# A decoder layer with retrieved experts: the last weights loaded behind the last gathered rows, the first queries in two halves

**Profile.** The page is one execution under the profiler, slowest core; times in us unless marked ns, Lnnn a source line. Parts: engine busy times, 40 slices in busy tenths (PEclk is TensorE's granted clock), DMA queues, the critical chain, the costliest instruction groups (busy, mean ns, idle before and its releaser), DMA issues.

```text
span 316.3 us, 4765 instructions; the slowest of 8 cores (313.3 to 316.3 us)
## 1 busy us (share of the span) xinstructions
PE 204.5 (65%) x1836; PEld 109.2 (35%) x1836; DVE 192.8 (61%) x534; ACT 78.3 (25%) x175; POOL 87.7 (28%) x79
## 2 busy tenths in 40 slices
PE   8999999999997940554316645045935333246985
PEld 3688786888554720111101412011400000002334
DVE  3475796710327878875888566986467454545462
ACT  3484317542114222101121212022420000000033
POOL 0000040500002763485205454123248433300000
PEclk9999999999999985555555755557775555556999
DMA  6999999999999999999999999999999999999940
GB/s 129 317 337 300 326 331 340 340 340 349 325 342 339 315 319 328 342 338 342 342 336 350 331 336 331 315 338 346 349 329 334 320 344 340 339 333 326 340 155 19
DMA packets 16150, 100.04 MB, mean 316 GB/s; under 512 B 2432, under 2 KB 3456, under 8 KB 4608
## 3 DMA queue, kind: packets, MB, share of 16 engines
q0 software_dynamic: 9504, 67.11, 63.2%
q1 hardware_dynamic: 6624, 32.63, 31.5%
HBM read 99.48 MB, written 0.26 MB: 315 GB/s over the span
## 4 chain that ended last, share of the span: by engine, by line
DMA 39%; DVE 11%; PE 9%; issue 5%; ACT 3%; POOL 2%; POOLq 0%; DVEq 0%; ACTq 0%
DMA w_raw<-uv,idx 28%; DMA w_raw<-uv,row_idx 11%; PE bank L264 5%; PE bank L1141 2%; POOL w_raw L1023 2%; DVE w_raw L1335 1%; DVE rows L1335 1%; DVE few_hit L1293 1%; ACT gelu L1214 1%; ACT L1182 1%; DVE diag L1343 1%; PE bank L1068 1%; POOL w_raw L1030 1%; PE bank L1077 1%; DVE top_i L1272 0%
## 5 line engine op out<-in xcount | busy, mean ns | idle before, releaser
L1141 PE MATMUL bank<-w_raw,diag 128*32 128x256 f32 x352 | 43.6, 584 | 83.5 <-DVE diag L1343 83.0
L1023 POOL DMA_INDIRECT w_raw<-uv,idx x42 | 50.2, 1195 | 73.3 <-PE bank L1141 61.3
L1335 DVE SCALAR_TENSOR_TENSOR w_raw<-w_raw,h 128x1024 f32<-128x1024 f32 x44 | 53.7, 1221 | 22.2 <-DMA w_raw<-uv,idx 21.6
L1141 PEld LDWEIGHTS bank<-w_raw,diag 128*32 128x32 f32 x352 | 8.6, 134 | 115.3 <-DVE diag L1343 114.2
L1214 ACT ACTIVATE gelu<-dots 128x1 f32<-128x1 f32 x64 | 13.0, 203 | 128.4 <-DVE w_raw L1335 87.8
L1343 DVE TENSOR_SCALAR diag<-fold,gelu,gate 128x32 f32<-128x32 f32 x64 | 25.3, 396 | 24.0 <-ACT gelu L1214 23.9
L1141 PE MATMUL bank<-rows,diag 128*32 128x256 f32 x160 | 19.1, 563 | 20.0 <-DVE diag L1343 20.0
L1335 DVE SCALAR_TENSOR_TENSOR rows<-rows,h 128x1024 f32<-128x1024 f32 x20 | 24.5, 1223 | 11.3 <-DMA rows<-uv,idx 11.3
L1023 POOL DMA_INDIRECT rows<-uv,idx x20 | 24.1, 1202 | 21.1 <-PE bank L1141 18.7
L482 PE MATMUL bank<-w_hi,hT 128*128 128x512 f32 x64 | 17.9, 391 | 0.2 <-ACT w_hi L183 0.2
L216 PE MATMUL bank<-w_hi,hT 128*128 128x512 f32 (+1 forms) x48 | 17.1, 370 | 0.1
(11 more groups left out here) (223 smaller groups left out, 327.6 us busy)
## 6 DMA issues: line engine op xcount, KB each, us to landing
w_raw<-wts SPq DMA_DIRECT2D x19, 1024.0 KB, 20.5
over_tokens<-wts SPq DMA_DIRECT2D x4, 1024.0 KB, 18.7
over_hi<-wts SPq DMA_DIRECT2D x2, 1024.0 KB, 15.6
space<-xT_win SPq DMA_DIRECT2D x2, 512.0 KB, 7.1
w_raw<-wts SPq DMA_DIRECT2D x2, 512.0 KB, 9.8
space<-xT_win SPq DMA_DIRECT2D x1, 1024.0 KB, 13.3
kq<-wts SPq DMA_DIRECT2D x1, 1024.0 KB, 10.4
over_lo<-wts SPq DMA_DIRECT2D x1, 1024.0 KB, 20.7
```

Of the source, the lines that this page charges most:

```text
L1023: pool.indirect_dma_start(rows[j % ROWS], None, uv, bass.IndirectOffsetOnAxis(idx[:, j:j + 1], 0))\
L1141: last = pe.matmul(Y[b][quarter(q), 0:QW], diag[j % 4][:, :], rows[j % ROWS][:, at:at + QW], start=first, stop=last_step)
L1335: dve.scalar_tensor_tensor(out=u, in0=u, scalar=1.0, in1=h2[j // BATCH_STEPS][:, :], op0=ALU.mult, op1=ALU.mult, accum_out=dots[:, j:j + 1 ...
```

**Old kernel.**

| | us |
|---|---|
| median of 3 runs (lowest to highest) | 319.03 (318.54 to 319.08) |
| profiled execution, its own time / span | 318.14 / 316.3 |
| DMA traffic, mean over the span | 100.04 MB, 316 GB/s |
| gathers (software queue) / loads and stores (hardware queue) | 67.11 MB / 32.63 MB |
| DMA traffic in the first 100 us (sum of the stretches) | 31.6 MB |
| share of DMA / DVE / PE in the chain that ended last | 39% / 11% / 9% |
| projection issued (into `kq`) | 67.35 |
| last query and gate weights issued | 81.57 to 84.5 |
| busy: PE 204.5, DVE 192.8, ACT 78.3, POOL 87.7 | |

**Computes.**

```python
h = rmsnorm(x, g_mix); rq, rk, rv, rg, sq, sk, sv = split(h @ w_in)
mixed = concatenate([retention(rq, rk, rv) * silu(rg), window_attention(sq, sk, sv)])
x = x + mixed @ w_out
h = rmsnorm(x, g_ffn)
q = h @ w_query                                   # 8 heads, 2 x 128 columns each
sc = q . sub_keys                                 # two lists of 128 scores for each head
expert, gate = best 16 of the sums of two lists, softmax of their scores
x = x + sum over 8 x 16 experts of gelu(h . emb_u[expert]) * gate * emb_v[expert]
gate = sigmoid(rmsnorm(x, g_ple) @ w_ple_gate)
x = x + gate * (p @ w_ple_proj)
```

**Change tried.** The embeddings `pT` and `U_PLE` are loaded by the second block, after both last v gathers have landed, instead of in the first block. Their products stand in the last batch's gate product, between its two pieces, into two banks of their own; the vector engine multiplies straight from there, and batch 0's output is finished in the tail, between the two pieces of batch 1. The first query product is made in two halves of 128 columns: the first in the first block, the second in the next block around the transpose of the first. Chunks 2 and 3 of batch 1's output product (of those left after the window part) come after the first scores; residual, square and root of batch 1 follow there. The gathers 0 to 3 go into new buffers rather than those of w_out, and gather 4 waits for that output product.

```diff
             sp.wait_ge(kw_done, TB - 1)
             sp.wait_ge(rkT_full, 1)
-            w.load(sp, U_PLE)
             for u in range(U_WQ + 3, U_PLE):
                 w.load(sp, u)
...
-            output(range(2), (1,))
-            pe.wait_ge(x1_done, 1)
-            turn_batch(pe, X1T, x1[:, 0, :], ident).then_inc(x1T_full, 1)
-            output(range(2, HC), (1,)).then_inc(output_full, 1)
+            output((0,), (1,))
+            pe.wait_ge(shared.x1_done, 1)
+            turn_batch(pe, X1T, x1[:, 0, :], ident).then_inc(shared.x1T_full, 1)
+            output((1,), (1,))
             for n in range(2 * QH):
                 pe.wait_ge(w.landed[U_WQ + n], 16)
-            pe.wait_ge(x1T_done, 1)
-            batch_product(pe, query_bank(psum, 0), ownT[:, :, batch(0)], query_unit(w, 0), range(HC), (0, KC - 1))
-            pe.wait_ge(sq2_done, BATCHES)
+            pe.wait_ge(shared.x1T_done, 1)
+            first_queries(pe, psum, w, ownT, 0, range(HC))
             pe.wait_ge(tables_made, 2)
+            mean_square_batch(pe, MS2, shared, 0)
+            first_queries(pe, psum, w, ownT, 0, range(HC, KC))
             pe.wait_ge(late_landed, ALL_LATE)
-            pe.matmul(MS2[:, 0:BATCHES], fold[:, :], sq2[:, :], start=True, stop=True).then_inc(ms2_full, 1)
-            batch_product(pe, query_bank(psum, 0), ownT[:, :, batch(0)], query_unit(w, 0), range(HC, KC), (0, KC - 1))
...
-        rows = w.free + [sb(f"rows{i}", [P, 2 * D])[:, :] for i in range(ROWS - len(w.free + w.free_late))] + w.free_late
+        fresh = [sb(f"rows{i}", [P, 2 * D])[:, :] for i in range(ROWS - len(w.free + w.free_late))]
+        rows = fresh + w.free + w.free_late
...
+        FINISHED = (1, 0, 2)
 
         @block.sync
         def _(sp):
-            for n, (b, i) in enumerate(pieces):
+            for i in range(LAST):
+                sp.wait_ge(last_v[i], 16)
+            w.load(sp, U_PLE)
+            sp.dma_start(shared.pT[:, :, :], p_t).then_inc(p_landed, 16)
+            for n, (b, i) in enumerate(pieces[f] for f in FINISHED):
...
                     last.then_inc(gate_full, 1)
+                    if (b, i) == (1, 0):
+                        embedding(1)
+                        embedding(0)
...
-            turn_first_queries()
-            first_scores()
+            first_queries(pe, psum, w, ownT, 1, range(HC))
+            turn_first(0)
+            first_queries(pe, psum, w, ownT, 1, range(HC, KC)).then_inc(panel_full, 1)
+            first_scores(0)
+            turn_first(1)
+            first_scores(1)
+            output_product(pe, psum, w, shared.mT, range(2, HC), 1).then_inc(shared.output_full, 1)
             copy(0)
-            turn_batch(pe, X1T, x1[:, 1, :], ident).then_inc(x1T_full, 1)
             for r in range(1, ROUNDS):
                 b, g = divmod(r, QH)
                 if r == QH:
-                    pe.wait_ge(x1T_done, 1)
+                    pe.wait_ge(shared.x1_done, BATCHES)
+                    turn_batch(pe, X1T, x1[:, 1, :], ident).then_inc(shared.x1T_full, 1)
+                    mean_square_batch(pe, MS2, shared, 1)
+                    pe.wait_ge(shared.x1T_done, BATCHES)
+                    pe.wait_ge(sc_read, 1)
...
-            def finish(b):
-
-                dve.wait_ge(emb_kept, b + 1)
-                for i, cols in enumerate(PIECES[b]):
-                    n = pieces.index((b, i)) + 1
-                    dve.wait_ge(sig_done, n)
-                    dve.tensor_tensor(sig[b][:, cols], sig[b][:, cols], emb[:, b, cols], ALU.mult).then_inc(mul_done, 1)
-                    dve.wait_ge(mul_done, n)
+            def finish():
+
+                for n, (b, i) in enumerate(pieces[f] for f in FINISHED):
+                    cols = PIECES[b][i]
+                    dve.wait_ge(emb_full, BATCHES - b)
+                    dve.wait_ge(sig_done, pieces.index((b, i)) + 1)
+                    dve.tensor_tensor(sig[b][:, cols], sig[b][:, cols], EMB[b][:, cols], ALU.mult).then_inc(mul_done, 1)
+                    dve.wait_ge(mul_done, n + 1)
                     dve.tensor_tensor(x2[:, b, cols], x2[:, b, cols], sig[b][:, cols], ALU.add).then_inc(out_done, 1)
```

More of the change, by code:

```diff
@@ L96, with __init__ @@
 class Shared:
-    def __init__(self, sb):
+    def __init__(self, sb, sem):
         self.ident, self.fold = sb("ident", [P, P]), sb("fold", [P, P])
@@ L107, in __init__ @@
         self.keys, self.pT = sb("keys", [P, 2, KEYS]), sb("pT", [P, PC, OWN])
-        self.rstd2 = sb("rstd2", [P, BATCHES])
+        self.sq2, self.ms2, self.inv2, self.rstd2 = (sb(n, [P, BATCHES]) for n in ("sq2", "ms2", "inv2", "rstd2"))
+        self.mT = sb("mT", [P, KC, OWN])
+        self.output_full, self.x1_done, self.x1T_full, self.x1T_done = (
+            sem(n) for n in ("output_full", "x1_done", "x1T_full", "x1T_done"))
+        self.sq2_done, self.ms2_full, self.inv2_done = (sem(n) for n in ("sq2_done", "ms2_full", "inv2_done"))
 class Weights:
@@ L279, in keep_turned_batch, with output_bank, residual_batch, square_batch @@
                              gain.rearrange("p (q c) -> p c q", c=2).unsqueeze(3).broadcast_to([P, 2, QUARTERS, BT]), ALU.mult)
+def output_bank(psum, b):
+    return psum[1 - b]
+def output_product(pe, psum, w, mT, chunks, b):
+    for k in chunks:
+        for n in range(2):
+            pe.wait_ge(w.landed[U_O + n + (0 if k >= HC else 2)], 16)
+        last = batch_product(pe, output_bank(psum, b), mT[:, :, batch(b)],
+                             lambda panel, h: w.place[U_O + panel + 2 - 2 * h], (k,), (HC, HC - 1))
+    return last
+def residual_batch(dve, psum, shared, b):
+    dve.wait_ge(shared.output_full, b + 1)
+    dve.tensor_tensor(shared.x1[:, b, :], output_bank(psum, b)[:, 0:QW], shared.own[:, b, :], ALU.add)\
+       .then_inc(shared.x1_done, 1)
+def square_batch(act, shared, b, scratch):
+    act.wait_ge(shared.x1_done, b + 1)
+    act.activation(scratch, shared.x1[:, b, :], ACT.Square, scale=float(D) ** -0.5, accum_out=shared.sq2[:, b:b + 1])\
+       .then_inc(shared.sq2_done, 1)
+def mean_square_batch(pe, bank, shared, b):
+    pe.wait_ge(shared.sq2_done, b + 1)
+    pe.matmul(bank[:, b:b + 1], shared.fold[:, :], shared.sq2[:, b:b + 1], start=True, stop=True).then_inc(shared.ms2_full, 1)
+def inverse_batch(dve, bank, shared, b, chain):
+    dve.wait_ge(shared.ms2_full, b + 1)
+    chain.step(dve.tensor_scalar(shared.ms2[:, b:b + 1], bank[:, b:b + 1], EPS, None, ALU.add))
+    chain.settle()
+    dve.reciprocal(shared.inv2[:, b:b + 1], shared.ms2[:, b:b + 1]).then_inc(shared.inv2_done, 1)
+def root_batch(act, shared, b):
+    act.wait_ge(shared.inv2_done, b + 1)
+    return act.activation(shared.rstd2[:, b:b + 1], shared.inv2[:, b:b + 1], ACT.Sqrt)
+FIRST_Q = (6, 7)
+def first_queries(pe, psum, w, ownT, p, chunks):
+    return batch_product(pe, psum[FIRST_Q[p]], ownT[:, :, batch(0)], query_unit(w, 0), chunks, (0, KC - 1),
+                         slice(p * P, (p + 1) * P))
 def query_bank(psum, r):
@@ L373, in mixer @@
         state = later(HH, P)
-        ret, ret_sq = later(HH, HD), later(HH, HD)
+        ret = later(HH, HD)
         silu = sb("silu", [P, HH, HD])
@@ L400, in mixer @@
             sem(n) for n in ("v_full", "v_kept", "state_full", "state_kept", "ret_full", "mixR_done"))
[L401 to L404, removed]
+        mixT_full, mT_done, steps = (sem(n) for n in ("mixT_full", "mT_done", "mixer_steps"))
         consts = [(cos[:, :, :], cos_c), (sin[:, :, :], sin_c), (gqk[:, 0:2], qk_gain), (wk[:, :, :], wk_c)]
@@ L423, in mixer @@
         MS1, STATE, MS2 = (psum[i] for i in (4, 4, 5))
-        OUTPUT, X1T = (psum[1], psum[0]), psum[2]
+        X1T = psum[2]
         @block.sync
@@ L546, in output @@
                 for k in chunks:
-                    for n in range(2):
-                        pe.wait_ge(w.landed[U_O + n + (0 if k >= HC else 2)], 16)
                     for b in batches:
-                        last = batch_product(pe, OUTPUT[b], mT[:, :, batch(b)], lambda panel, h: w.place[U_O + panel + 2 - 2 * h],
-                                             (k,), (HC, HC - 1))
+                        last = output_product(pe, psum, w, mT, (k,), b)
                 return last
@@ L747, in _ @@
             keep_mixed(1)
[L748 to L753, removed]
+            square_batch(act, shared, 0, mixS[:, :, :].rearrange("p h d -> p (h d)"))
+            root_batch(act, shared, 0)
         @block.gpsimd
@@ L919, in _, with experts @@
                .then_inc(mixR_done, 1)
-            def residual(b):
-                dve.wait_ge(output_full, b + 1)
-                dve.tensor_tensor(x1[:, b, :], OUTPUT[b][:, 0:QW], own[:, b, :], ALU.add).then_inc(x1_done, 1)
             dve.wait_ge(late_landed, ALL_LATE)
[L927 to L937, removed]
+            residual_batch(dve, psum, shared, 0)
+            dve.wait_ge(shared.x1T_full, 1)
+            keep_turned_batch(dve, ownT[:, :, batch(0)], X1T, gcol[:, 1, :]).then_inc(shared.x1T_done, 1)
```

(65 more changed lines are left out.)

29 lines of the change are left out of this document (9 added, 20 removed).

**Predicted.** Transfers were taken to bound the kernel where the change acts (DMA share 1.00 at 337 GB/s through the gathers). The terms -3.3 + 0.7 + 1.9 = -0.7 us gave 318.3 us, range 316.3 to 320.3.

**Effect.** Slower: a run takes 1.2% more time than it did.

| | before | after |
|---|---|---|
| median (lowest to highest), us | 318.95 (318.54 to 319.08) | 322.62 (321.35 to 323.65) |
| ratio, 95% interval | | 1.0117 (1.0087 to 1.0147) |
| last expert product starts, mean of 8 cores | 305.30 | 307.25 |
| from there to the last add, mean of 8 cores | 7.33 | 9.23 |
| first gather issued, mean of 8 cores | 99.31 | 101.30 |

The kernel became 3.7 us slower. The loss stands at two places: the gathers end 1.95 us later, although 1.11 MB have left the queue ahead of them, and the tail behind them is 1.9 us longer.

The account below looks back on a forecast made before the run.

Parts of the forecast that it names:

- 3.3 us leave the saturated stretch: Transfers through the gathers: removing projection and embeddings, 1.11 MB at 337 GB/s, saves 3.3 us.
- The first gather 0.9 us earlier, so the DMA idles only 0.7 us: At the first gather: weights run dry 3.3 us sooner, gather comes only 0.9 us earlier, DMA idles 0.7 us net.
- 1.9 us in the tail: Tail after the gathers: embedding products between gate pieces, projection's landing and batch 0's multiply and add cost 1.9 us together.
- The strongest way to the other side: Projection lands 2 us after PE is ready, DMA idles 1.5 us before the first gather: 321.1 us.
- Later index lists and a later last panel cost nothing: During the gathers: later idx of the second eight picks and later last query panel cost nothing, eight gathers being outstanding.

Follow-up runs that it names:

- the late load alone: Kernel before, with embeddings and projection loaded after the last v rows, their products between the tail's gate pieces, batch 0 finished there; mean span 316.8 us against 315.2.
- run 688: Not a follow-up run: a count, the 688 products TensorE has run in the changed kernel up to the end of its stop; no time of its own.

**Why the prediction was wrong.**

The forecast was a gain of 0.7 us, out of 3.3 saved by a load taken from the saturated stretch, 0.7 lost at the first gather and 1.9 lost in the tail; measured is a loss of 3.7 us (322.62 us against 318.95).

- **The main cause** is that the 1.11 MB taken from the queue ahead of the gathers saved nothing, while cutting the first query product into halves made the first gather later. With the late load alone the gathers ended 0.35 us earlier, not 3.3, and the mean span of the cores (first to last instruction, over all executions) grew by 1.6 us, as much as the tail. With the front of the change alone (halves, later outputs, new buffers) the gathers ended 2.3 us later in one profile, and the kernel took 320.36 us against 318.58. With the halves put back to one product in the changed kernel they ended 1.8 us earlier (1.3 us by the mean spans). The DMA engines of the changed kernel stood idle for 4.9 us between 94 and 112 us, against 1.0 before.
- **"3.3 us leave the saturated stretch"**: the bytes left, the time did not. A saturated queue bounds the time only as long as something is ready to follow. The weights ran dry before the first gather could be issued, and its data came some 2 to 3 us later still. What was saved ahead of that point was lost before 112 us, as idle time (3.3 us against 1.0 with the late load alone) and as a slower end of the weights (285 against 338 GB/s from 88 to 92 us in the changed kernel, mean of 8 cores).
- **"The first gather 0.9 us earlier, so the DMA idles only 0.7 us"** is the step that failed: the gather's time had the wrong sign, and the idle time, the term of the sum, grew by 3.9 us. The first gather came 2.0 us later in the mean (101.30 against 99.31). The half left for the second block costs twice 1.08 us there, in front of the first transpose and in front of the first scores, more than half of the whole product's two runs of 1.9 us. And the time won in the first block was not kept: TensorE stopped for 1.5 to 2.3 us behind the 20th product of the second group on all eight cores, and on four of them (2, 4, 6 and 7) the next 32 products then ran at the lower clock, 1.94 us for 1.08. The second block began only 0.5 us earlier (95.23 against 95.73), not the 1.9 us that half of the product weighs, and the first gather came 6.1 us after its start instead of 3.6.
- **"1.9 us in the tail"** came out at 1.9 us in the mean of the cores (7.33 to 9.23), but is made otherwise, so the match is partly luck. The embeddings' products and batch 0's finish are 1.4 us (8.7 us on the cores with nothing else amiss; the same 8.7 with only these two moved and the load early). On two cores (1 and 4, the latter the slowest) the clock fell to half at the gate products and cost 1.3 us (2.79 us for 1.51), and on two more (0 and 7) the embeddings landed up to 0.9 us after TensorE was ready. In the profiled execution the slowest core (320.0 us) was one with the fallen clock and the next (319.9 us) the one whose embeddings were 0.9 us late, so neither part alone decided the time.
- **The strongest way to the other side** was told as a projection that lands 2 us late, and a DMA idle of 1.5 us. The second was the right place, but 1.5 us against a growth of 3.9; the first was up to 0.9 us, on two cores. Even the 321.1 us of that case was passed.
- **"Later index lists and a later last panel cost nothing"** held as far as is seen. On four cores DVE stood still for over 6 us up to 114 to 116 us (6.4 on the slowest), yet from 112 to 130 us these four moved as much as the others (319 to 325 GB/s against 316 to 330). All eight moved less than before there (322 against 334 GB/s in the mean), which the late load alone shows in part (327); no run isolates the rest.

The parts fit within their scatter. In single profiles the gathers' end moves by -0.35 us (late load) and +2.3 (front), and 1.9 for the tail makes 3.85 us, against 3.67 in the medians; that the first two meet the measured 1.95 exactly is luck. By the mean spans the late part alone costs 1.6 us and the front alone 1.5, together 3.1, against 3.2 for the whole change (318.7 against 315.4).

What stays open: no experiment isolates why TensorE stops. Loading of instructions is the likely cause. The trace has one packet of 0.02 MB on the instruction queue between 90 and 94 us on the slowest core. And the stop stands at one count of instructions, whatever the products are: up to it TensorE has run 688 products and 689 weight loads in the changed kernel, and 689 and 690 in the kernel before, where it stood behind the 5th product instead of the 20th (first line: changed, core 4, up to the end of the stop; second: before, core 0). The next such stop follows 251 or 252 of these instructions later (third and fourth line: changed and before, both core 5).

```profile
0.00:93.50 93.50, 89.15 (x688) 65.47 (x689) 47.38 (x89) 38.69 (x64) 9.52 (x12) 1.00 0.96 315
0.00:94.20 94.20, 90.47 (x689) 65.71 (x690) 47.89 (x90) 39.25 (x66) 9.52 (x12) 1.00 0.97 317
94.27:101.40 7.13, 6.08 (x126) 4.20 (x125) 3.25 (x17) 0.74 (x2) 0.90 (x2) 1.00 0.75 265
93.10:101.80 8.70, 7.35 (x126) 4.64 (x126) 5.28 (x35) 3.18 (x5) 1.39 (x3) 1.00 0.89 303
```

TensorE went on at 93.4 to 94.9 us in the changed kernel and at 93.1 to 95.2 us on the five cores of the kernel before that stopped. Narrower products brought it to that place sooner, and not past it. Open too is DVE's stop, which cost nothing that is seen.

Instruction traffic of the kernel after between 90 and 94 us, on its slowest core:

```profile
q1 hardware_dynamic: 164, 1.20, 95.5%
q8 instruction: 1, 0.02, 1.5%
```

The Trainium skill ("Runtime: NRT & Kernel Launch", Instruction fetch mechanics) says that a sequencer streams its program in blocks of 16 KiB, or 256 instructions, over its own DMA queue, mostly hidden. The trace agrees with the packet's size (0.02 MB), and 251 or 252 products and weight loads from one stop to the next are near the 256 instructions. That it is hidden does not hold here, if the stop of 1.5 to 2.3 us is this loading.

**What to carry to other kernels.**

Bytes taken from a saturated queue are a gain only if what follows them can start as much sooner. So look first at what releases the next transfers, and add the time from issue to data. A product cut in two by columns has as much arithmetic and twice the instructions: 32 products of 128 columns took 1.08 us, 32 of 256 columns 1.91. What it costs depends also on what the other half now stands in front of. Work in a wait can be holding up TensorE's clock: with 1.05 us of it moved out of the last steps, and the load left early, three of six cores lost 1.3 us in the tail. And a profile of one execution is one sample: a shift of a few tenths of a microsecond between two of them says nothing.

**What the runs showed of the hardware.**

- The end of a queue of loads is slower than its middle at nearly the same share: 272 GB/s at 0.94 and 311 GB/s at 0.97 (88 to 96 us, slowest core), in the mean of 8 cores 285 and 315 GB/s at 0.99 and 0.98, against 338 and 339 in the same 8 us of the kernel before. A share of busy engines is not a rate.
- A half-empty TensorE in front of a short tail ran into half clock on some cores and not on others in one execution: 2 of 8 in the changed kernel, 3 of 6 with the embeddings' products moved to the tail and nothing else, none of 8 when keep-awake products took their place in the loop, none of 24 where they stayed in the loop. The two levels are seen in one shape: 2.79 us for 32 products at half clock, 1.51 us at full clock. The Trainium skill ("TensorE: Matmul & The Clock Gate", The HAM clock gate) has the clock at one of two levels, by how busy the engine is; the trace agrees with granted clocks of 0.50 and 1.00 (a stretch that holds both reads in between).
- TensorE can stop at a fixed count of its instructions for up to 2.3 us while the DMA engines are full (1.5 us on the slowest core), with nothing in the profile to wait for; the same stop is 0.23 to 0.78 us in the kernel before, on five of eight cores.
- From the issue of a first gather to its first data 2 to 3 us pass: issued at 98.18 us on one core and at 101.38 us on another, with the share of busy DMA engines back above 0.8 from about 100 and 104.5 us.
